# A hybrid decoder trunk on eight cores: three weight tiles in line, eight merge tiles between the key tiles, one key set, and value tiles in halves through the inversion

## Chip, cores and metric

The kernel runs on the 8 cores of one Trainium2 chip (trn2). All eight run one program on their own slice of the tokens, with no exchange between them. The metric is the device time in microseconds of the slowest core; the time of a kernel is the median of its runs.

## The reference

One decoder layer over 256 tokens of width 1024, batch 1. `h` is the normalised input. One wide projection of `h` gives the inputs of two mixers: a gated delta network (A) and a sparse attention (B). They are merged through sigmoid gates, projected, and added to `x`. Then comes a feed-forward that picks 16 of 16,384 experts for each token and head by two key halves.

```python
h = rms_norm(x, norm_mix)
proj = h @ w_in                        # q,k,v | z | beta | decay | nsa q | nsa kv | nsa gates | merge
qkv = silu(causal_depthwise_conv(qkv, conv_w))          # 4 taps
qa, ka = l2_normalize(...), l2_normalize(...)
a_mat = strict(einsum(k * beta, k) * decay)             # per head
u = triangular_solve(I + a_mat, v * beta)
w = triangular_solve(I + a_mat, k * beta * exp(g))
ob = gate0 * o_compressed + gate1 * o_selected + gate2 * o_window
x = x + (sigmoid(gA) * (oa @ W_A) + sigmoid(gB) * (ob @ W_B)) @ W_o
x = x + peer_ffn(rms_norm(x, norm_ffn))                 # top-16 rows of expert_u, expert_v
out = rms_norm(x, norm_final)
```

## The kernel before, in words

Each core owns 32 tokens at the end of a window of 256, and computes keys and values of the whole window itself. The order of the work is written out by hand, one instruction list for each engine, with semaphores between them. Every engine runs its list in order.

**Weights.** 78 tiles of 128 x 1024 float32 (512 KB) are streamed by SyncE in the order of use (line 352 on): keys `T_K` (tiles 0 to 3), the attention's keys and values `T_NK` (4 to 7), `T_Q`, `T_NQ`, `T_CMP`, `T_Z`, eight merge tiles (24 to 31), values `T_V` (32 to 35), eight more merge tiles, the two branch projections, the output projection, and the query weights and sub-keys of the feed-forward. The ring has 18 slots (`NSLOT`), six late tiles lie in the arena (`LATE`). Tile n waits until the tile 18 places before it has been used (semaphore `tiles_used`, which TensorE raises). Nothing else limits how many are under way. Between the tiles SyncE does other transfers at fixed places in its list:

- behind tile 17, the row of relative biases is written to DRAM (line 363) and, once that has landed, read back shifted (line 367);
- behind tile `NSLOT + T_NK` = 22, half of the 16x16 diagonal blocks of the triangular matrix go to DRAM (`blocks_out`, line 332; ScalarE issues the other half), and once they have landed they are read back as `Ub` (line 374);
- behind tile `NSLOT + T_CMP + 1` = 35, the solved blocks, which ScalarE has written to DRAM (line 981), are read into the diagonal of `TT` (line 337).

**TensorE.** It transposes the normalised tokens (line 438), projects the small token columns, then multiplies tile by tile: `project` gives 128 columns of all 256 tokens (8 matmuls of 128 x 256), `rows` gives 512 columns of the core's own 32 tokens from four tiles (32 matmuls of 128 x 128), and `to_columns` turns the result back after ScalarE has scaled it (`rows_out`). All matmuls made by `mm` are on line 394. A float32 matmul stands in the trace as two instructions.

**Keys and the triangular matrix.** After the convolution and silu, VectorE makes two key sets: `kn` (unit length) and `kb` (times beta). TensorE transposes both (line 513), ScalarE and VectorE move them to `XT`, and 16 matmuls of 64 x 128 give the matrix, which VectorE multiplies by the decay (`AT`, line 1268).

**Inversion.** VectorE inverts the 16x16 blocks (lines 1294 to 1312), waiting for `Ub` first. Then TensorE, ScalarE and VectorE double the block size three times (16 to 32, 64, 128): transposes of `TT` (lines 645, 708), products `Y` with `AT`, products `YTT`. The four value tiles (`v_tile`, each followed by a convolution and silu on VectorE), the transposes of the attention's probabilities (line 630) and a merge group are laid between the stages. The attention's output product gives 128 tokens x 6 x 64 partial sums, which VectorE weights by `coef`, adds to `onsa`, and TensorE transposes (line 741).

**End.** Branch and output projections, query scores, the choice of the experts on VectorE, then 32 pairs of rows gathered by GpSimd with indirect DMAs (line 1641: 128 rows of 8 KB each), one dot product (line 1582), gelu, weight (line 1567) and four matmuls a pair.

Of the kernel before, what the change touches and what calls it, by code (L numbers as in the profile page):

```python
# [39 lines left out]
T_K = 0  # L40
T_NK = T_K + N_K
# [4 lines left out]
T_MERGE = T_Z + N_Z  # L46
T_V = T_MERGE + N_MERGE // 2
T_MERGE2 = T_V + N_V
T_B = T_MERGE2 + N_MERGE // 2
# [22 lines left out]
def occupant(n):  # L72

    return IN_RING[IN_RING.index(n) - NSLOT]

# [27 lines left out]
G_Q, G_NQ, G_Z, G_MERGE, G_B, G_A, G_OUT, G_WQ = 0, 1, 2, 3, 7, 9, 11, 13  # L103
# [9 lines left out]
def build(nc, x, xown, stream, tokw, consts, params, masks, onehot, relb, nfinal, experts, bias_scratch, u_scratch, t_scratch, out):  # L113
    ctx = ExitStack()
    with ctx:
# [56 lines left out]
        kn, kb, vb = [at(15140 + 1024 * n, 1024).rearrange("p (i h d) -> p i h d", i=TT_, h=H) for n in range(3)]  # L172
        kn_f, kb_f = [at(15140 + 1024 * n, 1024).rearrange("p (i c) -> p i c", i=TT_) for n in range(2)]
        kd, kd_f, kbg = kn, kn_f, kb
        XT = xt[:, :].rearrange("p (x i q t) -> p x i q t", x=2, i=TT_, q=HP)
# [23 lines left out]
        oparts = at(25156, 384).rearrange("p (g b d) -> p g b d", g=G, b=3)  # L199
# [14 lines left out]
        onsa = at(12452, 128)  # L214

        obT = xt[:, 1024:1024 + HP * QN].rearrange("p (k t) -> p k t", k=HP)
        own_h = hT[:, :, OWN:T]
        rowbuf = at(28228, 4 * P).rearrange("p (b c) -> p b c", b=2)
# [29 lines left out]
        rqs = sm(16).rearrange("p (i h) -> p i h", i=TT_)  # L248
# [92 lines left out]
        def _(sp):  # L341
# [7 lines left out]
            for n in range(N_TILES):  # L349
                if n in LATE:  # L350

                    if n < T_WQ:
                        sp.wait_ge(sem("YTT_done"), 4)
                    else:
                        sp.wait_ge(sem("tiles_used"), T_MERGE2 + 8)
# [36 lines left out]
        def _(pe):  # L392
# [38 lines left out]

            pe.wait_ge(sem("ident_in"), 16)
# [19 lines left out]
            turned(0, 0)  # L452
            by_token(0, 4)
# [11 lines left out]
            project(3, T_K)  # L465
            project(4, T_K + 1)
# [6 lines left out]
            project(5, T_K + 2)  # L473
# [14 lines left out]
            project(6, T_K + 3)  # L488


            pe.wait_ge(sem("tok_evac"), 2)
# [16 lines left out]
            for f in range(4):  # L508
                i, which = f // 2, f % 2
                pe.wait_ge(sem("krows_ready"), f + 1)  # L510
                pe.wait_ge(sem("DT_in0" if i == 0 else "DT_in1"), 1)
                for q in range(HP):
                    m = pe.transpose(bank((3, 4, 2, 7)[f], q * P, P), (kb_f if which else kn_f)[:, i, q * P:(q + 1) * P],  # L513
                                     ident)
                m.then_inc(sem("fT_done"), 1)
# [3 lines left out]
            for r in range(4):  # L519
                i, p = r // 2, r % 2  # L520

                pe.wait_ge(sem(f"XT{i}_in"), 2)
                for q in range(HP):
                    m = mm(bank((5, 0, 1, 3)[r], q * P, P), XT[tri_rows(p), 0, i, q, :], XT[tri_rows(p), 1, i, q, :],
                           start=(q == 0))
                m.then_inc(sem("am_done"), 1)
# [45 lines left out]
            for g in range(G):  # L572
                dims = slice(DH * g, DH * g + DH)
                for b in range(2):
                    m = mm(bank((7, 5)[g], b * T, T), nq[dims, :, :], nsaf[dims, 2 + b, :], start=(b == 0))
                m.then_inc(sem("s_done"), 1)
# [15 lines left out]
            rows(2, T_MERGE, own_h)  # L592
            to_columns(4, G_Z)
            pe.wait_ge(sem("cmp_ready"), 2)
            mm(bank(1, 0, DH)[0:32], own_of, vraw).then_inc(sem("vfold_done"), 1)
            pe.wait_ge(sem("s_evac"), 2)
            rows(5, T_MERGE + 4, own_h)
            to_columns(2, G_MERGE)
# [10 lines left out]
            pe.wait_ge(sem("gates_fold"), 1)  # L609
# [4 lines left out]
            to_columns(5, G_MERGE + 1)  # L614
# [3 lines left out]
            for p in range(2):  # L618
                for q in range(HP):
                    m = mm(bank((0, 3)[p], q * QN, QN), XT[tri_rows(p), 0, TT_ - 1, q, :], qT2[tri_rows(p), 0, q, :],  # L620
# [4 lines left out]
            def probs_turned(g):  # L625

                pe.wait_ge(sem("p_ready"), g + 1)
# [5 lines left out]
            def v_tile(n):  # L633

                if n:
                    pe.wait_ge(sem("proj_evac"), N_K + N_NK + n)
                project(6, T_V + n)
# [3 lines left out]
            for g in range(4):  # L641
                i, h0 = g // 2, HP * (g % 2)
                pe.wait_ge(*[(sem("am_evac"), 5), (sem("cmp_ready"), 4), (sem("gates_fold"), 2), (sem("am_evac"), 5)][g])
# [3 lines left out]
            v_tile(0)  # L647
# [7 lines left out]
            pe.wait_ge(sem("pc_in"), 2)  # L655
            probs_turned(0)
            v_tile(1)
            for g in range(4):
# [4 lines left out]
                else:  # L663
                    pe.wait_ge(sem("gates_fold"), 3)
# [3 lines left out]
            pe.wait_ge(sem("pT_evac"), 1)  # L668
            probs_turned(1)


            for i in range(TT_):
                pe.wait_ge(sem("TT_ready"), 2 * i + 2)
# [5 lines left out]
            v_tile(2)  # L679
# [8 lines left out]
            for g in range(G):  # L688
                pe.wait_ge(sem("pc_ready"), g + 1)
                m = pe.transpose(bank(7, g * P, P)[0:32], pc_f[:, g, :], ident)  # L690
            m.then_inc(sem("pcT_done"), 1)
            v_tile(3)
# [8 lines left out]
            pe.wait_ge(sem("proj_evac"), N_K + N_NK + N_V)  # L701
            rows(6, T_MERGE2, own_h)
# [7 lines left out]
            pe.wait_ge(sem("pcT_evac"), 1)  # L710
            for g in range(G):
                mm(bank(7, (3 * g) * DH, DH), pcT[0:32, g, :], vcs[0:32, :], start=(g == 0))
                for b in range(2):
                    for i in range(TT_):
                        m = mm(bank(7, (3 * g + 1 + b) * DH, DH), PT[:, g, b, i, :],
                               tk[:, i, 2 * H + P * b + DH * g:][:, 0:DH], start=False, stop=(i == TT_ - 1))
            m.then_inc(sem("pv_done"), 1)
            to_columns(6, G_MERGE + 2)
# [6 lines left out]

            pe.wait_ge(sem("silu_done"), N_K + 1 + N_V)
            for i in range(TT_):
                for q in range(HP):
                    m = pe.transpose(bank(2 * i, q * P, P), convv[:, q, i * P:(i + 1) * P], ident)  # L729
                m.then_inc(sem("tr_done"), 1)  # L730
# [7 lines left out]
            pe.wait_ge(sem("gates_fold"), 4)  # L738
            rows(6, T_MERGE2 + 4, own_h)
            pe.wait_ge(sem("onsa_ready"), 1)  # L740
            pe.transpose(bank(7, 0, P), onsa, ident).then_inc(sem("obT_done"), 1)
# [3 lines left out]
            pe.wait_ge(sem("vb_ready"), 1)  # L745
            for h in range(H):
                m = mm(bank(1, h * DH, DH), TT[:, 0, h, :], vb[:, 0, h, :], start=(h == 0))
# [4 lines left out]
            for p in range(2):  # L752
                for q in range(HP):
                    m = mm(ps[tri_rows(p), 3, q * P:(q + 1) * P], kbg[:, 1, 2 * q + p, :], TT[:, 1, 2 * q + p, :],
                           start=(q == 0))
            m.then_inc(sem("nwT_done"), 1)
            to_columns(6, G_MERGE + 3)
            pe.wait_ge(sem("vn_evac"), 1)
            for q in range(HP):
                m = mm(bank(4, q * P, P), kd_f[:, 0, q * P:(q + 1) * P], vn[:, 0, q * P:(q + 1) * P], start=(q == 0))  # L760
            m.then_inc(sem("dS_done"), 1)
            pe.wait_ge(sem("vb_ready"), 2)
            for h in range(H):
                mm(bank(5, h * DH, DH), TT[:, 1, h, :], vb[:, 1, h, :], start=(h == 0), stop=False)
            pe.wait_ge(sem("obT_ready"), 1)
            for t in range(2):
# [112 lines left out]
        def _(act):  # L879
# [54 lines left out]
            for n in range(N_K):  # L934
                tile_done(T_K + n)
# [10 lines left out]
                act.activation(kth[:, n, :], convk[:, n, :], ACT.Tanh).then_inc(sem("tanh_done"), 1)  # L946
                if n == 2:
# [5 lines left out]
                    m.then_inc(sem("DT_in1"), 1)  # L953
                    decay_exp(0)
# [8 lines left out]
            act.activation(rq[:, 0:16], ssq[:, 0:16], ACT.Sqrt).then_inc(sem("rms_root"), 1)  # L963

            for f in range(2):
                act.wait_ge(sem("fT_done"), f + 1)
                act.activation(XT[:, f, 0], bank(3 + f), ACT.Copy).then_inc(sem("XT0_in"), 1)
# [36 lines left out]
            tile_done(T_MERGE + 3)  # L1004
            rows_out(2, G_MERGE, 0.5)
# [8 lines left out]
            tile_done(T_MERGE + 7)  # L1014
            rows_out(5, G_MERGE + 1, 0.5)
            act.wait_ge(sem("fT_done"), 5)
# [19 lines left out]

            for g in range(4):
                act.wait_ge(sem("T_done"), g + 1)
                act.activation(Tm[:, g // 2, HP * (g % 2):][:, 0:HP], bank(g), ACT.Copy).then_inc(sem("T_ready"), 1)
            values_in(0)  # L1040
# [3 lines left out]
            probs_out(0)  # L1044
            values_tanh(0)
            values_in(1)
            probs_out(1)
            for i in range(TT_):
                act.wait_ge(sem("T_done"), 5 + i)
# [4 lines left out]
            values_tanh(1)  # L1054
            values_in(2)
# [9 lines left out]
            values_tanh(2)  # L1065
            values_in(3)
# [713 lines left out]
```

## Time and profile before

| | us |
|---|---|
| runs | 283.90, 283.94, 280.17 |
| median | 283.9 |
| profiled execution, its own time | 280.45 |
| its span on the slowest core (core 5) | 278.6 |
| spans of the eight cores | 267.0 to 278.6 |
| TensorE, VectorE, ScalarE, GpSimd busy on core 5 | 188.0, 145.4, 71.2, 53.3 |
| bytes moved on core 5 | 78.88 MB, mean 283 GB/s |

The profile shows one execution; its durations belong to 280.45 us, not to the median. "x16" in a row is a count of instructions, "[3.78 <-issue]" is idle time ahead of the group and what ended it; "issue" names nothing that the profile shows.

### The profile page before, as it was taken

What the parts mean: (1) busy time and instruction counts of PE and PEld (TensorE: products, weight loads), DVE (VectorE), ACT (ScalarE), POOL (GpSimd) and SP (SyncE); (2) the same over time, 40 slices, a digit from 0 to 9 for tenths busy, and PEclk for the clock granted to TensorE, in tenths of its full rate; (3) what the DMA queues carried; (4) which work ended last, traced back from release to release, by engine and by line L of the source; (5) the groups of instructions that cost most, each with busy time, mean ns of one, the idle gap of its engine ahead of it and who ended that gap; (6) DMA issues with size and microseconds to landing.
All of it is one profiled execution on the core that took longest, in us unless ns stands there. A gap on an engine that the chain in (4) does not pass through costs nothing.

```text
span 278.6 us, 5535 instructions; the slowest of 8 cores (267.0 to 278.6 us)
## 1 busy us (share of the span) xinstructions
PE 188.0 (67%) x2276; PEld 135.0 (48%) x2276; DVE 145.4 (52%) x409; ACT 71.2 (26%) x185; POOL 53.3 (19%) x55
## 2 busy tenths in 40 slices
PE   0788999999749999999998988134302643333433
PEld 0565897787438899889987766000000100000000
DVE  0514654877950323452314238765698864454552
ACT  2602267221434442632123111150202100000003
POOL 2610000000000300000000012726500884344000
PEclk9999999999997799997589999855555555555555
DMA  6799993859995999999089992999999999999970
GB/s 155 193 300 343 336 343 122 280 155 300 279 352 109 291 313 310 353 362 339 4 271 291 318 350 47 340 322 316 323 342 348 355 339 346 347 345 342 396 326 19
DMA packets 22538, 78.88 MB, mean 283 GB/s; under 512 B 6557, under 2 KB 7589, under 8 KB 18544
## 3 DMA queue, kind: packets, MB, share of 16 engines
q1 hardware_dynamic: 15840, 43.96, 48.7%
q0 software_dynamic: 4912, 33.87, 34.9%
q10 hardware_dynamic: 1760, 0.69, 1.1%
q8 instruction: 18, 0.29, 0.4%
q14 instruction: 8, 0.07, 0.1%
HBM read 78.11 MB, written 0.40 MB: 282 GB/s over the span
## 4 chain that ended last, share of the span: by engine, by line
PE 39%; DMA 30%; DVE 15%; issue 9%; POOL 2%; ACT 2%; SPq 1%; DVEq 0%; POOLq 0%
PE ps L394 34%; DMA arena<-in_experts,arena 20%; DMA arena<-in_xown 4%; DMA arena<-in_x 3%; POOL arena L1641 1%; DVE arena L1303 1%; DMA u_scratch<-arena 1%; PE ps L645 1%; PE ps L417 1%; DMA arena<-u_scratch 1%; PE ps L513 1%; PE ps L729 1%; DVE arena L1268 1%; DVE arena L1489 1%; SPq L332 1%
## 5 line engine op out<-in xcount | busy, mean ns | idle before, releaser
L394 PE MATMUL ps<-arena 128*32 128x256 f32 (+8 forms) x592 | 69.2, 425 | 44.1 <-DVE arena L1567 40.7
L394 PEld LDWEIGHTS ps<-arena 128*32 128x32 f32 (+3 forms) x592 | 39.4, 159 | 72.6 <-DVE arena L1567 64.9
L394 PE MATMUL ps<-ring,arena 128*32 128x128 f32 (+3 forms) x960 | 39.4, 302 | 29.6 <-DVE arena L1567 16.7
L394 PEld LDWEIGHTS ps<-ring,arena 128*32 128x32 f32 (+1 forms) x960 | 28.1, 119 | 38.8 <-DVE arena L1567 20.2
L1582 DVE CUSTOM_DVE_ANT_0 arena<-arena 128x1024 f32<-128x1024 f32 x28 | 34.2, 1223 | 20.2 <-DMA arena<-in_experts,arena 20.1
L394 PE MATMUL ps<-arena,ring 128*128 128x256 f32 x192 | 44.6, 388 | 0.2 <-ACT arena L925 0.2
L1641 POOL DMA_INDIRECT arena<-in_experts,arena x28 | 35.0, 1249 | 33.2 <-PE ps L394 20.5
L394 PEld LDWEIGHTS ps<-arena,ring 128*128 128x128 f32 x192 | 36.5, 194 | 5.8 <-issue 0.5
L1133 ACT ACTIVATE arena<-arena 128x1 f32<-128x1 f32 x32 | 6.5, 203 | 68.4 <-DVE arena L1582 68.4
L1199 DVE SCALAR_TENSOR_TENSOR arena<-arena,small 128x256 f32<-128x256 f32 x24 | 11.6, 484 | 17.1 <-ACT arena L925 16.5
L893 ACT ACTIVATE arena<-ps 128x128 f32<-128x128 f32 (+1 forms) x17 | 4.8, 281 | 40.7 <-PE ps L394 40.7
L1567 DVE SCALAR_TENSOR_TENSOR arena<-cst,arena 128x32 f32<-128x32 f32 x32 | 8.0, 251 | 8.7 <-ACT arena L1133 8.7
L1622 POOL MEMSET xt<- 128x512 f32 x1 | 0.5, 524 | 55.5 <-PE ps L394 55.5
L1629 POOL COPY arena<-arena 128x1024 f32<-128x1024 f32 x1 | 1.2, 1164 | 50.2 <-DVE arena L1475 50.2
L438 PE MATMUL ps<-cst,arena 128*128 128x128 f32 x16 | 3.1, 348 | 8.8 <-DVE arena L1171 8.8
L1207 DVE SCALAR_TENSOR_TENSOR arena<-arena 128x256 f32<-128x256 f32 (+1 forms) x10 | 4.0, 397 | 7.4 <-ACT arena L1031 5.4
L924 ACT ACTIVATE arena<-ps 128x256 f32<-128x256 f32 x8 | 3.1, 386 | 16.3 <-PE ps L394 16.3
L1641 POOL DMA_INDIRECT ring<-in_experts,arena x3 | 4.3, 1421 | 15.6 <-PE ps L394 15.1
L438 PEld LDWEIGHTS ps<-cst,arena 128*128 128x128 f32 x16 | 2.6, 182 | 9.1 <-issue 8.8
L1357 DVE COPY arena<-ps 128x128 f32<-128x128 f32 x5 | 1.4, 287 | 9.6 <-PE ps L417 9.6
L1582 DVE CUSTOM_DVE_ANT_0 arena<-ring,arena 128x1024 f32<-128x1024 f32 x4 | 4.9, 1223 | 1.8 <-DMA ring<-in_experts,arena 1.8
L417 PE MATMUL ps<-cst,arena 128*128 128x128 f32 x18 | 5.7, 325 | 0.0
(262 smaller groups left out, 226.4 us busy)
## 6 DMA issues: line engine op xcount, KB each, us to landing
ring<-in_stream SPq DMA_DIRECT2D x72, 512.0 KB, 9.8
arena<-in_stream SPq DMA_DIRECT2D x6, 512.0 KB, 9.8
arena<-in_tokw SPq DMA_DIRECT2D x2, 592.0 KB, 5.4
arena<-in_x SPq DMA_DIRECT2D x2, 512.0 KB, 6.5
arena<-in_experts,arena POOLq DMA_INDIRECT x28, 18.0
cst<-in_consts ACTq DMA_DIRECT2D x1, 281.0 KB, 11.4
arena<-bias_scratch SPq DMA_DIRECT2D x4, 64.0 KB, 3.8
msk<-in_masks POOLq DMA_DIRECT2D x1, 144.0 KB, 8.5
```

The costliest lines, as they stand in the source:

```text
L332: queue.dma_start(diagonal(u_scratch, b), AT[rows, :, :, rows].rearrange("r i h c -> r (i h) c"))\
L394: return pe.matmul(o, lhsT, rhs, start=start, stop=stop, skip_group_check=True)
L417: m = pe.transpose(bank(b, j * P, P), rowbuf[:, group % 2, j * P:(j + 1) * P], ident)
L438: m = pe.transpose(bank(4 + 2 * i + first // 4, j * P, P), xn[:, i, k * P:(k + 1) * P], ident)
L893: act.activation(rowbuf[:, group % 2, 0:n], bank(b, 0, n), ACT.Copy, scale=scale)\
L924: act.activation(dst[:, n, TAPS - 1:], bank(b, 0, T), ACT.Copy)
L1133: act.activation(gelu[:, n:n + 1], dots[:, n:n + 1], ACT.Gelu_apprx_tanh).then_inc(sem("gelu_done"), 1)
L1199: m = stt(out=dst[:, n, :], in0=src[:, n, j:j + T], scalar=taps[:, w0 + TAPS * n + j:w0 + TAPS * n + j + 1], in1=dst[:, n, :], op0=ALU.mul ...
L1207: return stt(out=out, in0=half_tanh, scalar=1.0, in1=half, op0=ALU.add, op1=ALU.mult)
L1567: stt(out=La[:, n % 2, :], in0=own_of, scalar=gelu[:, n:n + 1], in1=gate_f[:, n:n + 1].broadcast_to([P, QN]), op0=ALU.mult, op1=ALU.mult)\
L1582: dve.tensor_tensor_reduce(prod, gslot[n % GSLOTS][:, 0:D], hrow, 1.0, 0.0, ALU.mult, ALU.add, dots[:, n:n + 1]).then_inc(sem("dots_done"), 1)
L1641: pool.indirect_dma_start(gslot[n % GSLOTS], None, experts, bass.IndirectOffsetOnAxis(ap=eidx[:, n:n + 1], axis=0))\
```

## The change

- **Order of the tiles.** `T_K` is (0, 1, 6, 11): merge tiles 2 to 5 and 7 to 10 stand between the key tiles. `T_NK` becomes 12, `T_CMP` 24, `T_V` 32; the other eight merge tiles are 36 to 43. From tile 32 on the places are the old ones.
- **Three in line.** SyncE waits for tile n - 3 to land before it issues tile n.
- **SyncE's list.** The block write stays behind tile `NSLOT + T_NK`, which is now 30. The read of the solved blocks stands behind tile `NSLOT + T_CMP + 2`, now 44. Tiles `T_WQ + 6` and `+ 7` wait for the last merge tile, as before.
- **TensorE.** 16 matmuls on a zeroed tile at the start and 2 more behind the second transposes. Merge groups 0 and 1 run between the key tiles. One key set `kh` (unit length times the root of beta) in place of two, so 8 transposes in place of 16 and one `XT`. Loops over heads and halves change their nesting (q outside, p inside). The first value tile stands ahead of the wait for the solved blocks, the others are split in halves. The attention's probabilities are weighted by `coef` on VectorE ahead of their transposes, and the output product gives the transposed result at once (10 matmuls of 128 columns, two row halves), so `onsa` and its transpose go. The last two merge groups stand behind the last products of the inversion.
- **ScalarE, VectorE, GpSimd** follow: a root of beta, one key product a half, the values times the root of beta, a smaller output evacuation.

```diff
-T_K = 0
-T_NK = T_K + N_K
+T_K = (0, 1, 6, 11)
+T_MERGE = (2, 7, 36, 40)
+T_NK = 12
...
-T_MERGE = T_Z + N_Z
-T_V = T_MERGE + N_MERGE // 2
-T_MERGE2 = T_V + N_V
-T_B = T_MERGE2 + N_MERGE // 2
+T_V = T_Z + N_Z
+T_B = T_MERGE[3] + N_MERGE // 4
...
+UNDER_WAY = 3
...
@@ sync
                     sp.wait_ge(sem("tiles_used"), occupant(n) + 1)
+                if n >= UNDER_WAY:
+
+                    sp.wait_ge(sem(f"slot{place(n - UNDER_WAY)}_in"), arrivals(n - UNDER_WAY))
                 sp.dma_start(slot(n), stream[n]).then_inc(sem(f"slot{place(n)}_in"), 16)
...
-                if n == NSLOT + T_CMP + 1:
+                if n == NSLOT + T_CMP + 2:
...
@@ tensor
+            def awake(n):
+                for k in range(n):
+                    mm(bank(0, 0, P), spare, spare)
+
+            pe.wait_ge(sem("zeroed"), 1)
+            awake(16)
...
-            project(3, T_K)
-            project(4, T_K + 1)
+            project(3, T_K[0])
+            project(4, T_K[1])
+            pe.wait_ge(sem("tok_evac"), 1)
+            rows(0, T_MERGE[0], own_h)
...
-            project(5, T_K + 2)
+            project(5, T_K[2])
+            to_columns(0, G_MERGE[0])
...
-            project(6, T_K + 3)
+            rows(1, T_MERGE[1], own_h)
+            arrived(T_K[3])
+            project_part(6, T_K[3], 0, 4)
+            to_columns(1, G_MERGE[1])
+            project_part(6, T_K[3], 4, KT).then_inc(sem("tiles_used"), 1)
...
-            for f in range(4):
-                i, which = f // 2, f % 2
-                pe.wait_ge(sem("krows_ready"), f + 1)
+            for i in range(TT_):
+                pe.wait_ge(sem("krows_ready"), i + 1)
...
-            rows(2, T_MERGE, own_h)
-            to_columns(4, G_Z)
...
-            rows(5, T_MERGE + 4, own_h)
-            to_columns(2, G_MERGE)
...
+            v_tile(0)
             pe.wait_ge(sem("T16_in"), 16 * NBLK)
...
-            v_tile(0)
+            pe.wait_ge(sem("pc_in"), 2)
+            probs_turned(0)
+            v_tile(1, 0, 4)
...
+            for g in range(G):
+                mm(ps[tri_rows(g), 7, 0:P], vcs[0:32, :], pcT[0:32, g, :], stop=False)
+            for b in range(2):
+                for i in range(TT_):
+                    for g in range(G):
+                        m = mm(ps[tri_rows(g), 7, 0:P], tk[:, i, 2 * H + P * b + DH * g:][:, 0:DH], PT[:, g, b, i, :],
+                               start=False, stop=(b == 1 and i == TT_ - 1))
+            m.then_inc(sem("obT_done"), 1)
...
@@ vector
-                tt(kn[:, i], heads(bank(i)), each(rq[:, 8 * i:8 * i + 8], DH), ALU.mult).then_inc(sem("krows_ready"), 1)
-                tt(kb[:, i], heads(bank(i)), each(rqs[:, i, :], DH), ALU.mult).then_inc(sem("krows_ready"), 1)
+                tt(kh[:, i], heads(bank(i)), each(rq[:, 8 * i:8 * i + 8], DH), ALU.mult).then_inc(sem("krows_ready"), 1)
```

## Rows read from the trace of the kernel before

**Rows 1.** Cores: span and mean granted TensorE clock.
```profile
core 4: 267.0 us, clock 0.801
core 5: 278.6 us, clock 0.785
```

**Rows 2.** Stretches of core 5: last columns are granted clock, DMA share, GB/s.
```profile
12.00:44.00 32.00, 29.38 (x157) 24.66 (x156) 13.79 (x48) 12.03 (x33) 2.77 (x5) 1.00 0.99 327
...
124.00:141.00 17.00, 17.00 (x193) 15.27 (x185) 5.92 (x12) 3.03 (x7) 0.00 (x0) 0.62 0.52 178
...
180.00:278.60 98.60, 35.53 (x272) 6.84 (x272) 58.58 (x153) 15.77 (x47) 35.00 (x27) 0.50 0.91 319
```

**Rows 3.** First gather, GpSimd's queue, core 5: start, length, idle before.
```profile
170.32 1.06 POOL L1641 DMA_INDIRECT arena<-in_experts,arena  x1 [6.50 <-DVE arena L1513]
```

**Rows 4.** First gather, core 4.
```profile
160.33 1.06 POOL L1641 DMA_INDIRECT arena<-in_experts,arena  x1 [6.61 <-DVE arena L1513]
```

**Rows 5.** Chain that ended last, core 5: start, length, what.
```profile
61.45 2.65 DMA arena<-u_scratch
...
73.76 1.14 PE ps L394 x8
...
125.55 2.79 PE ps L394 x20
```

**Rows 6.** SyncE's queue, core 5: start, length of issuing, line, count.
```profile
8.84 21.11 SPq L359 DMA_DIRECT2D ring<-in_stream  x18
30.00 1.54 SPq L363 DMA_DIRECT2D bias_scratch<-arena  x1
46.46 1.74 SPq L367 DMA_DIRECT2D arena<-bias_scratch  x4
48.24 2.91 SPq L359 DMA_DIRECT2D ring<-in_stream  x5
56.34 2.11 SPq L332 DMA_DIRECT2D u_scratch<-arena  x4
61.45 0.34 SPq L374 DMA_DIRECT2D arena<-u_scratch  x1
61.84 10.78 SPq L359 DMA_DIRECT2D ring<-in_stream  x13
78.66 9.35 SPq L337 DMA_DIRECT2D arena<-t_scratch  x8
```

**Rows 7.** Tiles issued from 61 to 63 us, core 5: us to landing.
```profile
DMA to landing us min/median/max: 3.9/4.4/4.9
```

**Rows 8.** Tiles issued from 48 to 52 us, core 5: us to landing.
```profile
DMA to landing us min/median/max: 6.0/7.6/9.1
```

**Rows 9.** TensorE, core 5, later in the inversion: start, length, what.
```profile
122.59 1.95 PE L394 MATMUL ps<-ring,arena 128*32 128x128 f32 x64
...
128.49 3.67 PE L394 MATMUL ps<-arena 64*64 64x64 f32 x32
...
141.17 0.48 PE L741 MATMUL ps<-cst,arena 128*128 128x128 f32 x1
```

**Rows 10.** TensorE, core 5, to 100 us, with the idle time before.
```profile
38.76 3.62 PE L394 MATMUL ps<-arena,ring 128*128 128x256 f32 x16
...
83.68 3.50 PE L394 MATMUL ps<-ring,arena 128*32 128x128 f32 x60 [3.78 <-issue]
...
93.08 2.71 PE L645 MATMUL ps<-cst,arena 128*128 128x128 f32 x16 [0.67 <-DVE arena L1375]
```

**Rows 11.** TensorE, core 4: first transposes of the inversion, and line 741.
```profile
90.83 1.94 PE L645 MATMUL ps<-cst,arena 128*128 128x128 f32 x16 [0.67 <-DVE arena L1375]
...
131.39 0.33 PE L741 MATMUL ps<-cst,arena 128*128 128x128 f32 x1
```

**Rows 12.** SyncE's queue, core 4: the tiles behind the bias round.
```profile
44.20 2.33 SPq L359 DMA_DIRECT2D ring<-in_stream  x5
```

**Rows 13.** Tiles issued from 63 to 66 us, core 5: us to landing.
```profile
DMA to landing us min/median/max: 4.8/5.9/6.9
```

More of the change, by code:

```diff
@@ L171, in build @@
         oa = at(14628, P)
[L172 to L175, printed above, removed]
+        kh, kg, vh = [at(15140 + 1024 * n, 1024).rearrange("p (i h d) -> p i h d", i=TT_, h=H) for n in range(3)]
+        kh_f = at(15140, 1024).rearrange("p (i c) -> p i c", i=TT_)
+        XT = xt[:, 0:1024].rearrange("p (i q t) -> p i q t", i=TT_, q=HP)
         Tm32 = xt[:, 0:512].rearrange("p (i h t) -> p i h t", i=TT_, h=H)
@@ L709, in _ @@
                 m.then_inc(sem("T_done"), 1)
[L710 to L718, printed above, removed]
+            v_tile(3, 0, 4)
             for i in range(TT_):
@@ L736, in _ @@
                 m.then_inc(sem("YTT_done"), 1)
[L738 to L741, printed above, removed]
+            pe.wait_ge(sem("proj_evac"), N_K + N_NK + N_V)
+            rows(6, T_MERGE[2], own_h)
+            pe.wait_ge(sem("obT_ready"), 1)
+            product(7, T_MERGE[3], 0, own_h)
+            product(7, T_MERGE[3] + 1, 2, own_h)
+            to_columns(6, G_MERGE[2])
+            product(7, T_MERGE[3] + 2, 4, own_h)
+            product(7, T_MERGE[3] + 3, 6, own_h)
+            pe.wait_ge(sem("silu_done"), N_K + 1 + N_V)
+            for i in range(TT_):
+                for q in range(HP):
+                    m = pe.transpose(bank(2 * i, q * P, P), convv[:, q, i * P:(i + 1) * P], ident)
+                m.then_inc(sem("tr_done"), 1)
+            to_columns(7, G_MERGE[3])
             pe.wait_ge(sem("TT_ready"), 7)
-            pe.wait_ge(sem("vb_ready"), 1)
+            pe.wait_ge(sem("vh_ready"), 1)
             for h in range(H):
-                m = mm(bank(1, h * DH, DH), TT[:, 0, h, :], vb[:, 0, h, :], start=(h == 0))
+                m = mm(bank(1, h * DH, DH), TT[:, 0, h, :], vh[:, 0, h, :], start=(h == 0))
             m.then_inc(sem("vn_done"), 1)
@@ L1203, in convolve, with fold @@
                 return m
+            def fold(group, b, gates):
+                dve.tensor_copy(gates, columns(group, b)).then_inc(sem("gates_fold"), 1)
             def gated(out, half_tanh, half):
@@ L1387, in _ @@
             link(tt(coef, coef, gsig[:, 0:6].rearrange("p (g b) -> p g b", g=G), ALU.mult))
+            for g in range(G):
+                for b in range(2):
+                    m = ts(Sb[:, g, b], Sb[:, g, b], coef[:, g, 1 + b:2 + b], None, ALU.mult)
+                m.then_inc(sem("p_weighted"), 1)
+            for g in range(G):
+                s = pc[:, g, g, 0:NCMP]
+                ts(s, s, coef[:, g, 0:1], None, ALU.mult).then_inc(sem("p_weighted"), 1)
             def values_conv(n):
@@ L1430, in _ @@
                     .then_inc(sem("TT_ready"), 1)
+            fold(G_MERGE[2], 6, mg[:, 8:12, :])
+            for i in range(TT_):
+                dve.wait_ge(sem("tr_done"), 4 + i)
+                dve.wait_ge(sem("beta_root"), 1)
+                tt(vh[:, i], heads(bank(2 * i)), each(root_beta[:, i, :], DH), ALU.mult).then_inc(sem("vh_ready"), 1)
             dve.wait_ge(sem("vn_done"), 1)
             dve.tensor_copy(vn[:, 0, :], bank(1)).then_inc(sem("vn_evac"), 1)
-            fold(4, 6, mg[:, 12:16, :])
+            fold(G_MERGE[3], 7, mg[:, 12:16, :])
             dve.wait_ge(sem("zeroed"), 8)
@@ L1710, in _layout @@
     ar = np.arange
-    by_columns(w_in, ar(512, 1024), T_K)
+    for n in range(N_K):
+        by_columns(w_in, ar(512 + P * n, 512 + P * n + P), T_K[n])
     by_columns(w_in, ar(1024, 1536), T_V)
@@ L1721, in _layout @@
     merge = by_rows(w_in[:, m0:m0 + 2048])
-    stream[T_MERGE:T_V], stream[T_MERGE2:T_B] = merge[:8], merge[8:]
+    for n in range(4):
+        stream[T_MERGE[n]:T_MERGE[n] + 4] = merge[4 * n:4 * n + 4]
     v_cols = [ar(kv0 + ((b * 2 + 1) * G) * DH, kv0 + ((b * 2 + 1) * G) * DH + P) for b in (1, 2)]
```

198 lines of the change are left out of this document (92 added, 106 removed).

## Prediction

> **What bounds the kernel now.** The span of each core comes first: 267.0 us on core 4, 278.6 us on core 5, the slowest [rows 1]. The stretches of core 5 come next. From 180 us to the end the DMA engines are 91% busy, move 319 GB/s, and TensorE is idle most of the time [rows 2]. That is the gather of the expert rows, and it takes as long as its bytes take: from the first gather to the end 108.3 us on core 5 (278.6 - 170.32) and 106.7 us on core 4 (267.0 - 160.33) [rows 1, 3, 4]. So the change can only move the moment of the first gather; I carry that shift to the end one to one. The first gather has eight such rows, from 160.0 us to 170.3 us.
>
> Before the gather the chain of waits is TensorE's program, with one gap that is not TensorE's: the 16x16 diagonal blocks leave for DRAM, come back, and are solved on VectorE, and TensorE starts again at 73.76 us [rows 5]. SyncE's queue shows how this round is placed [rows 6]: 18 tiles issued from 8.84 us, the bias write at 30.00, its reload at 46.46 (the write was behind 18 tiles), five tiles from 48.24, the block write at 56.34, its reload at 61.45, thirteen tiles, and the solved blocks from 78.66 us.
>
> **The change part by part.** I work on core 5 unless said otherwise.
>
> 1. *The bias round.* SyncE now waits for tile n-3 before it issues tile n. The DMA engines were 99% busy at 327 GB/s from 12 to 44 us [rows 2], so the 18 tiles are in no sooner. The bias write is issued after tile 17, so later than at 30.00, but behind three tiles and not eighteen: it should land when it did, and tile 18 is issued at 48.2 us as before. Bounds: 3 us sooner (if the write only needs a free queue), 5 us later (the second rival).
>
> 2. *The block write moves behind eight more tiles.* This is the step on which the forecast rests. The code writes the blocks out when n is NSLOT + T_NK. T_NK goes from 4 to 12, so n goes from 22 to 30: SyncE must issue tiles 18 to 30, each with three in line, before it writes a block. Tile 30 needs tile 27 landed. The cadence with three in line lies between a lone tile's 3.9 us [rows 7] plus some 0.35 us to wake and issue, over three, that is 1.42 us, and 0.524 MB at 327 GB/s, 1.60 us. I take 1.5. The first tile behind the bias round took 6.0 us [rows 8], so tile 18 lands at 54.2, tile 27 at 54.2 + 9 x 1.5 = 67.7, and the block write starts at 68.1 us where it started at 56.34 [rows 6]: 11.8 us later. Three tiles are ahead of it in the queue, for which I add 0.7 us. VectorE waits for the reload in order, and the query convolution, the scores and the softmax are all queued behind that wait. TensorE's restart goes from 73.76 [rows 5] to 86.3 us.
>
> 3. *The head of TensorE's program.* Eight merge tiles between the key tiles add two groups of 1.95 us [rows 9] and two transposes, some 4.5 us. One key set in place of two removes 8 transposes, two evacuations, and two VectorE products. The attention matrix is then ready about 3 us later than at 56.34, at 59 us. All of it ends before 68.1 us, so I cost it at nothing. If step 2 is wrong this cover is gone and it costs 3 us. The 16 and 2 waking matmuls lie in TensorE's idle time before its data arrive: nothing.
>
> 4. *The solved blocks.* They are now read behind tile 44, which needs tile 41 landed. The reload is issued at 61.45 + 12.5 = 74.0, tile 31 at 74.4, it lands at 78.3, and tile 41 at 78.3 + 10 x 1.5 = 93.3. The section starts at 93.7 us and not at 78.66 [rows 6]. Its length has no clean row: the block write and its landing took 5.1 us (56.34 to 61.45) [rows 6], and 14.4 us is the upper end (78.66 to TensorE's transposes at 93.08 [rows 10], which did not wait for it). Its eight issues alone took 9.35 us; with a shorter line they should go faster, so I take 9 us to the landing. The transposes start at 102.7 us, not at 93.08. TensorE itself comes there at 86.3 + (93.08 - 73.76) = 105.6, less the merge groups with their stall (3.78 + 3.50 [rows 10] + 1.95), plus the first value tile, 3.62 [rows 10]: 100.0 us. It waits 2.7 us.
>
> 5. *From there to the first gather.* Core 4 ran this undisturbed: 160.33 - 90.83 = 69.5 us [rows 4, 11]. Gone from it are one value tile, 3.6 us, and half of the branch's output product with its transpose (2.79 us [rows 5], the new form has 10 matmuls of 128 columns, I take 1.5 us): 64.6 us. The other two merge groups stay in it. TensorE comes out of a wait, and the group behind the 3.78 us stall took 3.50 us where the same group took 1.95 us elsewhere [rows 9, 10], so I add 1.6 us for the low clock: 66.2 us. The halves of the value tiles are meant to lie between small matmuls. Core 5 lost time there: from 93.08 to 141.17 it took 48.1 us, core 4 only 131.39 - 90.83 = 40.6 us [rows 9 to 11], and core 5's clock was 0.62 from 124 to 141 us [rows 2]. I count that this drop does not come back.
>
> **The sum.** Core 5: 102.7 + 66.2 = 168.9 against 170.32, 1.4 us sooner. Core 4 issues tile 18 at 44.20 [rows 12], 4.0 us before core 5, so its transposes start at 98.7 and its first gather at 164.9 against 160.33, 4.6 us later. The average is +1.6, and I take +2 us, as the cores share the memory in the gather. The profiled execution took 280.45 us, 1.8 us around its span of 278.6; its sum is 282.5 us. The runs have a median of 283.9 us (280.17, 283.90, 283.94), 3.5 us above it, which would give 285.9. I state 284.5, between the two. Of this, 2% is 5.7 us, about what a measurement of this kernel can tell from no change.
>
> The Trainium skill (DMA: Bandwidth & Descriptors, "Anatomy of one DMA") puts a transfer at about 2 us plus its bytes at 436 GB/s. For one tile that is an estimated 3.2 us, and a cadence of 1.2 us with three in line; the trace's lone tile took 3.9 us. By the page, tile 27 would be in at 65.0 us and the whole would come out nearer to the first rival.
>
> **Rivals.**
> *SyncE's line is no bound, and the inversion gains.* With a cadence of 1.42 us and 5.1 us for the solved blocks, the block write starts at 67.4 us, tile 41 is in at 91.7 and the blocks at 97.2 us. TensorE then comes last, at 99.2 us, without a wait, and 64.6 us follow: first gather at 163.8 on core 5 (6.5 sooner) and, 4.0 us before that, at 159.8 on core 4 (0.5 sooner). From the median that is 280.4 us by the average, and 277.4 us where cores like 5, with the low clock, set the end. I put it at 277; a shorter gather with all cores closer together is the way below that. For it: the clock of 0.62 and the stall of 3.78 us. Against it: core 4 has no such clock loss to give back.
> *Three in line do not fill the memory.* Tiles issued behind others took 4.8 to 6.9 us [rows 13]; with 5.35 us and 0.35 to wake, three give 1.9 us a tile. That costs 0.4 us a tile from tile 3 to 17 (5.6 us), again for nine tiles to 27 and ten to 41 (7.6 us): 13 us more, 297 us. It decides from about 1.6 us a tile, where the time passes 2% slower. Against it: the lone tile's 3.9 us.
> *The change doesn't do what it says.* The low clock stays, and the early merge groups only move work: what step 4 delays and step 5 saves cancel, 284 us.
>
> **How the numbers follow.** Forecast 0.43, first rival 0.27, second 0.20, third 0.10. The forecast's own range is 280 to 289. The range of 8 in 10 goes from 274 (the first rival and a little more) to 295 (most of the second). Faster by over 2% is most of the first rival, 0.24; slower by over 2% the second and the forecast's upper edge, 0.28; within 2% 0.48.
>
> **What would show it.** Right: SyncE's block write starts at 66 to 70 us although VectorE's products of line 1268 ended near 59; VectorE's wait for the reload is 10 us or more in place of 2.7; TensorE is idle from about 75 to 86 us; the solved blocks are issued from 91 to 96 us; from the first transposes to the first gather it takes 64 to 67 us on every core, and no core has a clock near 0.6 in it. Wrong: a block write before 62 us, a cadence over 1.7 us a tile, or a first gather before 160 us on the average core.

## The result: 295.7 us, slower

| | before | after |
|---|---|---|
| median of 10 runs each, us | 283.88 (280.17 to 287.02) | 295.66 (292.79 to 301.82) |
| ratio, 95% interval | | 1.0425 [1.0366, 1.0483] |
| profiled execution, its own time | 280.45 | 299.53 |

The profiled execution of after took 3.9 us more than its median, and in it cores 4 to 7 ran at a lower granted clock than cores 0 to 3, so the rows come from core 3. That of before took 3.4 us less than its median. Differences between the two traces are therefore larger than the 11.8 us between the medians. Cores of after, span and mean granted clock:

```profile
core 3: 293.6 us, clock 0.767
...
core 6: 297.7 us, clock 0.694
...
die 0 (median of its cores): 290.7 us, clock 0.774
die 1 (median of its cores): 293.5 us, clock 0.697
```

SyncE's queue of after, core 3 (start, length of issuing), against [rows 6]:

```profile
8.24 38.79 SPq L362 DMA_DIRECT2D ring<-in_stream  x18
47.08 0.50 SPq L366 DMA_DIRECT2D bias_scratch<-arena  x1
50.63 2.07 SPq L370 DMA_DIRECT2D arena<-bias_scratch  x4
52.82 23.96 SPq L362 DMA_DIRECT2D ring<-in_stream  x13
76.83 1.89 SPq L332 DMA_DIRECT2D u_scratch<-arena  x4
81.83 0.34 SPq L377 DMA_DIRECT2D arena<-u_scratch  x1
82.26 23.76 SPq L362 DMA_DIRECT2D ring<-in_stream  x14
106.12 4.15 SPq L337 DMA_DIRECT2D arena<-t_scratch  x8
```

The first 18 tiles now take 38.8 us to issue, where 21.1 us sufficed, because SyncE waits for landings. The block write starts at 76.8 us and the solved blocks are read at 106.1 us.

The waits this makes, in three queues of core 3 (the bracket is idle time ahead of the group and what ended it). VectorE, first in core 5 of before, then here:

```profile
64.13 0.18 DVE L1294 TENSOR_SCALAR arena<-arena 128x8 f32<-128x8 f32 x1 [2.71 <-DMA arena<-u_scratch]
...
85.09 0.17 DVE L1320 TENSOR_SCALAR arena<-arena 128x8 f32<-128x8 f32 x1 [19.24 <-DMA arena<-u_scratch]
```

TensorE, the restart behind the inverted blocks, and the first transposes of the inversion:

```profile
94.68 1.65 PE L397 MATMUL ps<-arena 64*128 64x256 f32 x6 [18.52 <-DVE arena L1353]
...
113.79 1.42 PE L663 MATMUL ps<-cst,arena 128*128 128x128 f32 x11 [2.44 <-DMA arena<-t_scratch]
```

GpSimd, the first gather:

```profile
177.96 1.06 POOL L1663 DMA_INDIRECT arena<-in_experts,arena  x1 [5.24 <-DVE arena L1534]
```

VectorE stands 19.2 us for one reload, where it stood 2.7 us before, and TensorE stands 18.5 us behind it. From the first transposes to the first gather it is 64.2 us.

Stretches of core 3 (the last columns are granted clock, DMA share, GB/s):

```profile
12.00:44.00 32.00, 29.17 (x257) 24.00 (x255) 13.02 (x46) 8.18 (x29) 2.17 (x5) 0.95 0.86 266
52.00:76.00 24.00, 23.14 (x259) 18.04 (x257) 11.42 (x21) 5.27 (x12) 0.00 (x0) 1.00 0.82 248
...
178.00:293.60 115.60, 42.86 (x370) 11.64 (x370) 67.21 (x192) 16.76 (x51) 40.91 (x33) 0.53 0.92 313
```

And the ten tiles that core 3 issued from 54 to 75 us:

```profile
DMA to landing us min/median/max: 4.3/5.9/8.3
```

With three in line the memory is not full: 266 GB/s from 12 to 44 us, where core 5 of before moved 327 [rows 2]. From 54 to 75 us a tile lands in 5.9 us, so three in line give one in about 1.97 us, and 0.524 MB in 1.97 us is 266 GB/s; the trace has 248 GB/s from 52 to 76 us. In the gather, whose transfers GpSimd issues without this limit, the rate is nearly as before (313 GB/s; 319 in [rows 2]).

Means over the eight cores, from the same rows of each core's trace (us; "tail" is from the first transposes to the first gather, "gather" from there to the core's end):

| | block write | solved read | first transposes | first gather | tail | gather |
|---|---|---|---|---|---|---|
| before | 54.4 | 77.7 | 91.6 | 164.4 | 72.8 | 110.1 |
| after | 72.3 | 102.2 | 110.0 | 180.4 | 70.4 (cores 0 to 3: 66.7) | 111.8 |

The inversion starts 18.3 us later. The tail gives 2.4 us back on the average, 4.6 us on cores 0 to 3 (71.3 to 66.7).

### The profile page after: what moved, and what is told of

It reads as the page before. It is cut to its first block, busy times and chain, and to the rows that moved or that the text cites. A ratio compares the mean times of both kernels' runs of the same rounds, so it can differ in the third digit from the quotient of the medians.

```text
span 297.7 us, 5648 instructions; the slowest of 8 cores (288.4 to 297.7 us)
## 1 busy us (share of the span) xinstructions
PE 206.6 (69%) x2303; PEld 147.3 (49%) x2303; DVE 145.3 (49%) x409; ACT 70.2 (24%) x185; POOL 52.9 (18%) x56
## 4 chain that ended last, share of the span: by engine, by line
PE 45%; DMA 33%; DVE 10%; issue 6%; POOL 2%; ACT 1%; SPq 1%; DVEq 0%; POOLq 0%
PE ps L397 41%; DMA arena<-in_experts,arena 20%; DMA ring<-in_stream 8%; DMA arena<-in_tokw 2%; DMA arena<-in_x 2%; DMA arena<-t_scratch 2%; POOL arena L1663 1%; SPq L337 1%; PE ps L420 1%; PE ps L663 1%; DVE arena L1222 1%; DVE arena L1520 0%; DVE arena L1522 0%; DVE arena L1523 0%; PE ps L642 0%
## 5 line engine op out<-in xcount | busy, mean ns | idle before, releaser
L397 PE MATMUL ps<-arena 128*32 128x256 f32 (+9 forms) x628 | 75.7, 430 | 56.6 <-DVE arena L1588 41.6
L397 PEld LDWEIGHTS ps<-arena 128*32 128x32 f32 (+4 forms) x628 | 44.3, 165 | 86.1 <-DVE arena L1588 65.8
L397 PE MATMUL ps<-ring,arena 128*32 128x128 f32 (+3 forms) x960 | 40.6, 319 | 24.1 <-DVE arena L1588 17.1
L397 PE MATMUL ps<-arena,ring 128*128 128x256 f32 x192 | 55.3, 451 | 0.1
L397 PEld LDWEIGHTS ps<-arena,ring 128*128 128x128 f32 x192 | 42.2, 226 | 8.8 <-issue 0.8
L397 PEld LDWEIGHTS ps<-ring,arena 128*32 128x32 f32 (+1 forms) x960 | 30.0, 128 | 33.2 <-DVE arena L1588 20.6
L1222 DVE SCALAR_TENSOR_TENSOR arena<-arena,small 128x256 f32<-128x256 f32 x24 | 11.6, 485 | 25.6 <-ACT arena L946 25.1
L1320 DVE TENSOR_SCALAR arena<-arena 128x8 f32<-128x8 f32 x1 | 0.2, 175 | 15.5 <-DMA arena<-u_scratch 15.5
L1430 DVE TENSOR_TENSOR arena<-arena,ps 128x512 f32<-128x512 f32 x4 | 2.7, 687 | 7.3 <-PE ps L397 7.3
L420 PE MATMUL ps<-cst,arena 128*128 128x128 f32 x18 | 6.0, 341 | 0.0
L1198 DVE TENSOR_TENSOR arena<-ps,par 128x512 f32<-128x512 f32 x4 | 2.8, 688 | 6.0 <-PE ps L447 6.0
## 6 DMA issues: line engine op xcount, KB each, us to landing
arena<-in_experts,arena POOLq DMA_INDIRECT x28, 18.5
```

What stands on the lines that cost most here:

```text
L397: return pe.matmul(o, lhsT, rhs, start=start, stop=stop, skip_group_check=True)
L420: m = pe.transpose(bank(b, j * P, P), rowbuf[:, group % 2, j * P:(j + 1) * P], ident)
L1222: m = stt(out=dst[:, n, :], in0=src[:, n, j:j + T], scalar=taps[:, w0 + TAPS * n + j:w0 + TAPS * n + j + 1], in1=dst[:, n, :], op0=ALU.mul ...
```

## Experiments

The change has four parts that can be taken apart: the places of the two small rounds in SyncE's list, the limit on tiles in line, the engines' new programs with the order of tiles that they need, and the waking matmuls. My theory was that the places and the limit cost the time and the programs gain some; the rival, that the programs themselves lose it.

### 1. The block write back behind tile 22

```diff
-                if n == NSLOT + T_NK:
+                if n == NSLOT + 4:
```

> The changed kernel with the block write of SyncE back behind tile 22; the solved blocks still behind tile 44. Theory (SyncE's line decides): the block write starts at 62 to 65 us in place of 67 to 77, the reload lands some 10 us sooner and TensorE restarts near 83 us, but SyncE still has 22 tiles at 1.8 to 1.9 us each ahead of the solved blocks, so these are read at 105 us or later and the whole stays at 293 to 298 us. Rival (only the placement of the block write decides): the 10 us come back, 285 us. Rival (TensorE's own new program is the longer one): no change, and the transposes of the inversion are not preceded by a wait for the solved blocks.

297.29 us, ratio 1.0546 [1.0417, 1.0675]: no gain. SyncE's queue, core 2:

```profile
60.87 1.90 SPq L332 DMA_DIRECT2D u_scratch<-arena  x4
65.80 0.34 SPq L377 DMA_DIRECT2D arena<-u_scratch  x1
66.24 40.39 SPq L362 DMA_DIRECT2D ring<-in_stream  x22
106.72 4.52 SPq L337 DMA_DIRECT2D arena<-t_scratch  x8
```

TensorE, core 2:

```profile
114.75 1.54 PE L663 MATMUL ps<-cst,arena 128*128 128x128 f32 x6 [17.13 <-DMA arena<-t_scratch]
```

The block write is 13.7 us earlier in the mean (58.6 us), but the solved blocks are still read behind tile 44, at 103.0 us. The wait has only moved, from the reload to the solved blocks. The chain has two gates in one list, and the second was just as late.

### 2. Both rounds back: block write behind tile 22, solved blocks behind tile 35

```diff
-                if n == NSLOT + T_CMP + 2:
+                if n == NSLOT + 17:
```

(with the edit of 1).

> The changed kernel with both rounds of SyncE back where they stood: the block write behind tile 22, the read of the solved blocks behind tile 35; still three tiles in line. Theory: block write at 62 to 65 us, solved blocks read at 83 to 88 us, first gather some 12 us sooner, 281 to 287 us. Rival (three in line do not fill the memory, and that alone costs): still 290 us or more. Rival (TensorE's program): no change.

283.24 us, ratio 1.0029 [0.9989, 1.007]. First transposes at 94.3, first gather at 160.6 us in the mean, 3.8 us sooner than before; yet the whole isn't faster: from the first gather to the end it takes 116.1 us, where before took 110.1. TensorE's waits on core 2 (in total, times, longest):

```profile
PE ps L397 <- DMA ring<-in_stream: 21.8, 12, 4.5
```

GpSimd, the eighth gather, first core 2 here, then core 4 of experiment 4 (no limit):

```profile
191.27 0.93 POOL L1663 DMA_INDIRECT ring<-in_experts,arena  x1 [19.73 <-PE ps L397]
...
178.31 0.94 POOL L1663 DMA_INDIRECT ring<-in_experts,arena  x1 [1.91 <-PE ps L397]
```

The gathers that go into the weight ring need the tiles there used up. With three in line SyncE issues its last tile at 166.8 us in the mean, behind the first gather, where without a limit (experiment 4) it does so at 150.1 us. So GpSimd waits in the middle of the stretch that bounds the kernel: 19.7 us on core 2, which has the longest wait, 11.0 us in the mean of the eight cores, against 2.5 us in experiment 4. The limit has a second price, behind the rounds.

### 3. No limit, places as changed

```diff
-UNDER_WAY = 3
+UNDER_WAY = 99
```

> The changed kernel without the wait for tile n-3; the placements as changed (behind tiles 30 and 44). Theory: the slots are free, so SyncE issues tiles 18 to 30 at once and is at the block write by 60 us, but the blocks are behind 13 tiles in the queue: reload landed near 72 us, solved blocks read near 85 us, 280 to 286 us. Rival (only the placement decides): 292 us or more, the block write as late as in the changed kernel.

289.2 us, ratio 1.0288 [1.0167, 1.0409]: 6.5 us under after, less than I had expected. SyncE's queue, core 4:

```profile
61.12 7.00 SPq L332 DMA_DIRECT2D u_scratch<-arena  x4
75.24 0.34 SPq L377 DMA_DIRECT2D arena<-u_scratch  x1
...
93.55 9.00 SPq L337 DMA_DIRECT2D arena<-t_scratch  x8
```

The write is early but its landing isn't: 14.1 us from 61.12 to 75.24, where it took 5.1 us in [rows 6] (means: 15.1 and 5.4 us). Thirteen tiles went out right ahead of it, and it comes home behind their bytes.

### 4. Both rounds back and no limit

> The changed kernel with both placements back and without the wait for tile n-3: what is left is the new program of the other engines. Theory: the inversion's saving of 4 to 5 us shows against the kernel before, 277 to 282 us. Rival (the early merge groups and the later ones cost what the rest saves): 283 to 286 us. If it is over 290 us, SyncE's line was not the cause.

278.83 us, ratio 0.9874 [0.9835, 0.9913]. What is left of the change are the engines' programs and the order of tiles, and together they gain 1.3% (2% is not reached): the rival has fallen. SyncE's queue, core 4:

```profile
49.85 3.33 SPq L362 DMA_DIRECT2D ring<-in_stream  x5
59.29 1.80 SPq L332 DMA_DIRECT2D u_scratch<-arena  x4
63.15 0.34 SPq L377 DMA_DIRECT2D arena<-u_scratch  x1
63.53 9.94 SPq L362 DMA_DIRECT2D ring<-in_stream  x13
81.42 9.27 SPq L337 DMA_DIRECT2D arena<-t_scratch  x8
```

SyncE is through with tile 22 at 53.2 us and waits for the attention matrix until 59.3 us. In the mean the write starts at 58.2, 3.8 us later than before: that is the price of the longer head of TensorE's program, seen once its cover is gone (step 3 gave 3 us).

### 5. The limit alone, on the kernel before

```diff
+                if n >= 3:
+                    sp.wait_ge(sem(f"slot{place(n - 3)}_in"), arrivals(n - 3))
```

> The kernel before with one edit: SyncE waits for tile n-3 before it issues tile n. Theory (three in line move 1.9 us a tile, less than the memory gives): SyncE reaches the block write at 59 to 62 us in place of 53 to 57, the solved blocks at 84 to 90 us, the last tiles land later, 286 to 290 us. Rival (the cadence only hurts because of the placements behind tiles 30 and 44): no change, 281 to 285 us.

286.1 us, ratio 1.015 [0.9897, 1.0404]: the interval takes in no change. The trace is clearer: block write +3.4, solved read +9.0, first gather +6.7 us in the mean. It is one execution of 287.36 us beside one of 280.45, so these differences are larger than that of the medians.

### 6. Limit of six, both rounds back

> The changed kernel with both placements back (tiles 22 and 35) and six tiles in line in place of three. Theory: six in line fill the memory (some 325 GB/s from 12 to 44 us, not 283), and small transfers wait less than without a limit, so as without a limit or up to 2 us better: 276 to 280 us. Rival (any wait for a landing costs the line its rhythm): 281 to 284 us, as with three in line.

278.75 us, ratio 0.9929 [0.9879, 0.9979], as without a limit. DMA issues (KB each, median us to landing):

```profile
ring<-in_stream SPq DMA_DIRECT2D x72, 512.0 KB, 9.4
...
u_scratch<-arena SPq DMA_DIRECT2D x4, 16.0 KB, 1.9
u_scratch<-arena ACTq DMA_DIRECT2D x4, 16.0 KB, 2.0
```

### 7. No limit, block write back alone

> The changed kernel without a limit, with the block write back behind tile 22, and the solved blocks still behind tile 44. Theory: the block round is as in the kernel with everything put back (TensorE restarts near 78 us), but the solved blocks come behind 22 tiles (1.45 us each) and are read near 95 us and not at 81: the transposes of the inversion wait for them some 5 to 8 us; 283 to 287 us. Rival (without a limit the placement of the solved blocks is free): 277 to 280 us.

292.24 us, ratio 1.0415 [1.0259, 1.0571], worse than I had expected. SyncE's queue, core 5:

```profile
66.06 25.25 SPq L362 DMA_DIRECT2D ring<-in_stream  x22
91.43 14.54 SPq L337 DMA_DIRECT2D arena<-t_scratch  x8
```

Behind 22 tiles that nothing held back, eight reads of 16 KB take 14.5 us to issue here and 16.4 us in the mean (4.2 us on core 3 of after, 4.8 us in the mean), and the first transposes are at 103.8 us in the mean. The place of the solved read behind tile 44 costs time with the limit and without.

### 8. Without the waking matmuls

Experiment 4 without `awake(16)` and `awake(2)`.

> As the kernel with both placements back and no limit, and without the 16 + 2 matmuls on the zeroed tile. They wrote nothing that is read. Theory: they lie in time in which TensorE waits for its data, so the first transposes take 240 ns in place of 130 each, and the time stays as with them, 277 to 281 us. Rival (the warm start is what gained against the kernel before): 282 us or more.

278.46 us, ratio 0.9918 [0.9857, 0.9979], against 278.83 and 0.9874 [0.9835, 0.9913] in experiment 4: no gain from them can be seen. They do what they are for: on core 0 the first eight transposes take 1.06 us with them and 1.94 us without. With the limit of three they were not tried.

### 9. The rounds on GpSimd's queue, limit of three, then six

```diff
-                if n == NSLOT + T_NK:
...
@@ gpsimd
+            pool.wait_ge(sem("am_evac"), 4)
+            for b in range(NBLK // 2):
+                blocks_out(pool, b, "U_out_pool")
+            pool.wait_ge(sem("U_out"), 16 * NBLK // 2)
+            pool.wait_ge(sem("U_out_pool"), 16 * NBLK // 2)
+            pool.dma_start(Ub, u_scratch).then_inc(sem("U_in"), 16)
+            pool.wait_ge(sem("Tb_out"), 16)
+            for b in range(NBLK):
+                blocks_in(pool, b)
```

> The changed kernel, three tiles in line, with the block round and the read of the solved blocks taken out of SyncE's list and given to GpSimd, which waits for nothing else there. Theory (the change lost because these transfers stood behind tiles 30 and 44 in SyncE's list): with them in no list of tiles the block write starts at 59 to 64 us, TensorE restarts near 80 us, and the time is that of both placements back, 281 to 286 us. Rival (the blocks are late because the DMA engines are full of early tiles, whichever queue issues them): 288 us or more.

283.89 us, ratio 1.0061 [1.002, 1.0102]: nearly all of the loss comes back with the order of tiles, the limit and the arithmetic untouched; only SyncE no longer stops for the rounds. GpSimd, core 4:

```profile
70.62 0.58 POOL L1634 DMA_DIRECT2D arena<-u_scratch  x1 [6.88 <-DMA u_scratch<-arena]
89.63 4.46 POOL L337 DMA_DIRECT2D arena<-t_scratch  x8 [18.43 <-DMA t_scratch<-arena]
```

So with three in line it was the place in SyncE's list that cost, not the bytes ahead. With a limit of six:

> As the last, with six tiles in line. Theory: 276 to 281 us, as with both placements back and six in line, and faster than the kernel before. Rival: the small transfers on GpSimd's queue take turns with six tiles and come late, 282 us or more.

294.56 us, ratio 1.0445 [1.0354, 1.0536]: here my theory was wrong and the rival right. GpSimd, core 4:

```profile
59.18 2.31 POOL L332 DMA_DIRECT2D u_scratch<-arena  x4 [20.93 <-DVE arena L1281]
78.52 0.58 POOL L1634 DMA_DIRECT2D arena<-u_scratch  x1 [17.02 <-DMA u_scratch<-arena]
97.92 4.46 POOL L337 DMA_DIRECT2D arena<-t_scratch  x8 [18.83 <-DMA t_scratch<-arena]
```

DMA issues (median us to landing):

```profile
u_scratch<-arena ACTq DMA_DIRECT2D x4, 16.0 KB, 13.6
u_scratch<-arena POOLq DMA_DIRECT2D x4, 16.0 KB, 6.0
```

ScalarE's four block writes are the same in 6 and here. They land in 2.0 us there and in 13.6 us here (12.7 to 14.6 on the eight cores; 4.7 to 6.0 with three in line). What differs is that in 6 SyncE stops for the matrix before it writes its blocks, so the line of tiles drains, while here it issues tiles without a stop. So the pause that looked like a loss most likely kept the round short; no run gave back the pause alone, so this is argued and not shown.

The Trainium skill (DMA: Bandwidth & Descriptors, "Issuing engines are not separate DMA queues") says that DMAs of several engines end on the same 16 DMA engines and that issuing from another engine saves only the issuing time. The 13.6 us on ScalarE's queue agree. Experiment 9's first half isn't against it: what GpSimd's queue saved was the wait of SyncE's list for landed tiles.

### 10. Four in line, both rounds back

> The changed kernel with both placements back (tiles 22 and 35) and four tiles in line. The median landing of a tile was 5.6 us with three in line; if that is latency, four give (5.6 + 0.3) / 4 = 1.5 us a tile, as much as the memory gives, 310 to 325 GB/s from 12 to 44 us, and 277 to 280 us. Rival (the tiles only queue behind each other, so the landing grows with the line): 1.8 us a tile and 281 to 284 us.

276.17 us, ratio 0.9789 [0.9693, 0.9884]: faster than both kernels; whether it beats the kernel before by a full 2% the interval leaves open, and it overlaps with those of experiment 6 (up to 0.9979) and of no limit (up to 0.9913), so that four is better than six or no limit isn't shown. SyncE's queue, core 4:

```profile
61.53 1.81 SPq L332 DMA_DIRECT2D u_scratch<-arena  x4
...
67.17 18.95 SPq L362 DMA_DIRECT2D ring<-in_stream  x13
86.20 6.19 SPq L337 DMA_DIRECT2D arena<-t_scratch  x8
```

DMA issues:

```profile
ring<-in_stream SPq DMA_DIRECT2D x72, 512.0 KB, 6.8
```

Issuing the thirteen tiles behind the reload takes 18.5 us in the mean, against 21.3 us with three in line (experiment 2), 15.4 with six and 7.7 without a limit. The first ones go out at once, so a thirteenth of this is less than the time per tile. The first gather is at 160.5 us in the mean and the gather stretch takes 109.3 us; the eighth gather waits 2.1 us in the mean.

### 11. Four in line on the kernel before

> The kernel before with four tiles in line and nothing else. Theory (the 2% that the repaired kernel with four in line gains are the new program of the engines, and the limit of four itself gives little): 282 to 285 us, as the kernel before. Rival (the limit of four gives the gain by itself, as block rounds and instructions find shorter queues): 276 to 280 us.

281.64 us, ratio 0.9981 [0.99, 1.0061]. The limit alone gives nothing. This interval and that of 10 don't touch, though by little, so what 10 has over it comes from the engines' programs with their order of tiles.

### The parts together

Medians, us; each beside a before of 282.4 to 283.9:

| tiles in line | rounds as changed | block write back | both back | kernel before |
|---|---|---|---|---|
| 3 | 295.7 | 297.3 | 283.2 | 286.1 |
| 4 | | | 276.2 | 281.6 |
| 6 | | | 278.8 | |
| no limit | 289.2 | 292.2 | 278.8 | 283.9 |

From left to right, moving both rounds back is worth 12.5 us with the limit of three and 10.4 us without; from row 3 to no limit it is 4.4 to 6.5 us. Both together are worth 16.8 us, less than the sum of the two taken one at a time from after (12.5 and 6.5): they overlap in part. The engines' programs gain 4.4 us against the before measured beside them (283.25 to 278.83).

## Why the prediction missed

It said 284.5 us, in a range of 274 to 295, with slower by over 2% at 0.28. The time is 295.7, just above the range. The path that it named was right: the block write behind tile 30, the solved blocks behind tile 44. What failed is the cadence of three tiles in line. Steps 2 and 4 put it at 1.5 us with bounds of 1.42 and 1.60, both too low for the measured 1.7 to 2.0 us, and step 1 put the same thing at nothing for the first 18 tiles. By its own signs of being wrong, a cadence over 1.7 us is one. The second rival described what happened, with its 1.9 us a tile and 297 us, and had 0.20.

1. *Bias round (step 1).* "Tile 18 is issued at 48.2 us as before" was wrong, though inside its upper bound: 50.4 against 46.5 us in the mean, 3.9 us later. It argued that full DMA engines bring 18 tiles in no sooner, and missed that three in line don't keep them full. The rival's price here was 5.6 us.
2. *Block write (step 2).* Forecast 11.8 us later, measured 17.9 in the mean (54.4 to 72.3). Of the 6.1 us, 3.9 are the bias round. From tile 18 to the write it took 21.9 us against a forecast of 19.9 (68.1 - 48.2). With the 6.4 us that the step gave the first tile and the last issue, nine cadences are 15.5 us, 1.72 each; on core 3 (76.83 - 52.82 - 6.4) / 9 = 1.96.
3. *Head of the program (step 3).* Hidden, as said: VectorE waited 19.2 us. Uncovered it costs 3.8 us (experiment 4).
4. *Solved blocks (step 4).* From block write to their read: 29.9 us against 25.6 forecast; put on ten cadences, 1.5 + 4.3 / 10 = 1.93 us. From their read to the transposes 7.8 us against 9.0; TensorE's wait 2.44 us against 2.7.
5. *Tail (step 5).* 66.2 us forecast, 66.7 measured on cores 0 to 3 (64.2 to 67.7). Cores 4 to 7, at their lower clock, took 73.8 to 75.1. That it would be so on every core can't be said from this execution; the cores of experiment 2 have 65.1 to 67.3 us. The drop of the clock on core 5 of before is gone there, as forecast. Core 5 from 110 to 150 us (granted clock third from the end), before and experiment 2:

```profile
110.00:150.00 40.00, 40.00 (x582) 35.79 (x580) 15.21 (x33) 12.56 (x29) 0.52 (x1) 0.83 0.80 273
...
110.00:150.00 40.00, 37.83 (x679) 31.46 (x676) 15.44 (x37) 13.65 (x34) 0.37 (x1) 1.00 0.86 281
```

Without a limit (experiment 4) the tail is 70.0 us, so the agreement holds only with three in line; why was not looked into.

The sum: the transposes were forecast 9.6 us later on core 5 and 7.9 us on core 4, 8.8 us in the mean, and came 18.3 us later in the mean of eight cores. Of the 9.6 us between, the steps above give 9.0: 3.9 (bias round), 2.0 (tile 18 to block write), 4.3 (block write to solved read), less 1.2 (from there to the transposes). The first gather came 15.9 us later (14.3 on cores 0 to 3), not 1.6 or 2, and the gather stretch, which the forecast left as it was, grew by 1.7 us. These rows don't add up to the 11.8 us of the medians, as both traces lie off their medians; how the difference is shared among the terms stays open.

What was misread is a row that stood there. The bounds came from a lone tile's 3.9 us [rows 7] and from the full memory's rate of 327 GB/s, which belongs to eighteen tiles in line. [Rows 13], of two tiles, showed tiles issued behind a few others landing in 4.8 and 6.9 us, which is near the state that a limit of three holds the queue in: 5.9 / 3 = 1.97 us. Landing time grows with what is in line. Medians over the ring's tiles, lowest and highest core: 5.4 to 5.8 us with three (after), 6.4 to 6.8 with four (experiment 10), 9.2 to 9.5 with six (6), 10.1 to 13.2 without a limit (4). Dividing the lone tile's by three takes none of this in.

The Trainium skill's price of 2 us plus bytes at 436 GB/s (DMA: Bandwidth & Descriptors, "Anatomy of one DMA"), a fit for single transfers issued from GpSimd, gave an estimated 1.2 us a tile for these, which SyncE issues; the measured 1.7 to 2.0 us are farther from it than from the row. The measurement decides.

As for the other rivals: SyncE's line was the bound, so the first fell. The third fell too: the tail did become shorter. But the forecast looked at one price of the limit only. Experiment 2 shows the other: the stream's last tiles are late, and GpSimd waits for their slots in the gather (11.0 us in the mean at the eighth, 19.7 at most). And step 2, on which the forecast said it rests, could have been undone without any gain (experiment 1), since step 4's gate stood at nearly the same time: of two gates in a row, each had to be priced as if the other were gone.

## What to carry to other kernels

A limit on transfers in line is priced by the landing time of transfers that have as many ahead of them, divided by the limit, and not by that of a lone one. Where it comes out above the time that the bytes take at full rate, as here with three, expect a loss, and try one more in line before giving the limit up (three 283.2, four 276.2 us). A small round trip written behind tile n in a queue's list starts when tile n does: when tiles are put ahead of it, its number has to stay, and each later gate on the same chain has to be looked at too. When an engine pauses in its stream before a small round, look at what the pause is worth before taking it away.

## What the runs showed of the hardware

- Eight cores streaming 512 KB tiles, rate from 12 to 44 us: 266 to 299 GB/s a core with three in line, 286 to 315 with four, 304 to 324 with six, 303 to 327 without a limit.
- ScalarE's writes of 16 KB with a limit of six tiles landed in 2.0 us when SyncE's stream had stopped before them, in 13.6 us when it had not (experiments 6 and 9).
- Issuing takes longer with a long line: eight reads of 16 KB took SyncE 4.8 us with three tiles in line (after), 5.8 with four (10), 7.5 with six (6), 7.4 and 16.4 without a limit (4 and 7), all in the mean. The last two differ in the number of tiles issued just ahead (13 and 22); beyond that the cause wasn't looked into.
- Waking matmuls ahead of the first transposes halve the time of these (1.94 to 1.06 us on core 0, experiments 8 and 4) and leave the kernel's time where it was.
